# A decoder layer in split-precision matmuls: the first norm's order of work, the queue of the small loads, and attention one block earlier

## The edit

The first norm's root is taken with Sqrt on ACT and a reciprocal on DVE in place of Ln and Exp, and a Sqrt on a constant is put ahead of x. ACT scales both token halves of x, columns 0 to 511 first. TensorE transposes eight column tiles ahead of the first sum, six behind it and two behind the third unit, and the copies out of PSUM are spread in the same way; TensorE's parts of the first quarter of `early` become 1 and 3 in place of 0 and 1. The small loads go from the queue of SP to that of ACT, spread over units 10 to 19, `wgl` at unit 36. The small product of `wgk` moves from `U_GV` to the third quarter of `U_GQK`. The scores and the softmax of block 0 move to the last quarter of `U_GQK`, those of block g + 1 to quarter g of `U_GV`, and the first decays of the recurrent part to its last quarter. The loops over `U_GQK` and `U_GR` are written out. One unit of the merge is copied ahead of the last `yg`.

```diff
-PE_PARTS = ((0, 1), (5, 7), (5, 7), (5, 7), (5, 7), (7,), (7,), (7,))
+PE_PARTS = ((1, 3), (5, 7), (5, 7), (5, 7), (5, 7), (7,), (7,), (7,))
...
-                if q == 1:
-                    sp.dma_start(vrows[0:88, 1, :], rows(conv_b[0], P)).then_inc(vec_in, 16)
-                    sp.dma_start(vrows[88:104, 1, :], rows(g2[0], P)).then_inc(vec_in, 16)
-                    sp.dma_start(vrows[104:112, 1, :], rows(bgk[0], P)).then_inc(vec_in, 16)
-                    sp.dma_start(vrows[112:116, 1, :], rows(ggla[0], P)).then_inc(vec_in, 16)
...
+            act.wait_ge(consts, 1)
+            own(act.activation(eps[:, 1:2], eps[:, 0:1], ACT.Sqrt))
             for t in range(2):
                 act.wait_ge(x_in[t], 16)
                 act.activation(x_junk[:, t], x_tok[:, t], ACT.Square, accum_out=ssq1[:, t:t + 1]).then_inc(xsq_done, 1)
-            act.wait_ge(consts, 1)
             act.wait_ge(xsq_done, 2)
-            rstd_of(rs1[:], ssq1[:], D).then_inc(n1_rstd, 1)
+            act.activation(rs1[:], ssq1[:], ACT.Sqrt, scale=1.0 / D, bias=eps[:, 0:1]).then_inc(n1_root, 1)
             act.wait_ge(n1_rstd, 1)
-            act.activation(x_tok[:, 1], x_tok[:, 1], ACT.Copy, scale=rs1[:, 1:2]).then_inc(xs_act, 1)
-            for n, (dst, src) in enumerate(((xnT[:, 0:4], ps[:, 0]), (xnT[:, 4:8], ps[:, 1]), (xnT[:, 8:12], b56),
-                                            (xnT[:, 12:14], b7.rearrange("p (a t) -> p a t", a=2)),
-                                            (xnT[:, 14:16], ps[:, 0, 0:2]))):
+            for cols in (slice(0, NB), slice(NB, D)):
+                for t in range(2):
+                    act.activation(x_tok[:, t, cols], x_tok[:, t, cols], ACT.Copy, scale=rs1[:, t:t + 1]).then_inc(xs_done, 1)
+
+            def x_from(n):
+
+                b7_pair = b7.rearrange("p (a t) -> p a t", a=2)
+                dst, src = ((xnT[:, 0:4], ps[:, 0]), (xnT[:, 4:8], ps[:, 1]), (xnT[:, 8:12], b56),
+                            (xnT[:, 12:14], b7_pair), (xnT[:, 14:16], b7_pair))[n]
                 act.wait_ge(x_tr, n + 1)
                 act.activation(dst, src, ACT.Copy).then_inc(xnT_ready, 1)
 
...
             def xa_hi(pair):
                 pairs, slot = slice(2 * pair, 2 * pair + 2), slice(2 * (pair % 2), 2 * (pair % 2) + 2)
                 act.wait_ge(col_taken, pair // 2 + 1)
...
-                act.wait_ge(xnT_ready, 5)
+                act.wait_ge(xnT_ready, (1, 2, 3, 5)[pair // 2])
...
+            x_from(0)
+            x_from(1)
+            def vectors(part):
+
...
+                if part == 0:
+                    act.dma_start(vrows[0:88, 1, :], rows(conv_b[0], P)).then_inc(vec_in, 16)
...
             hi(u, 0)
             xa_hi(0)
+            x_from(2)
             xa_hi(1)
             hi(u, 1)
             hi(u, 2)
+            x_from(3)
             for q in range(1, 4):
                 for k in range(6 * q - 3, 6 * q + 3):
                     hi(u, k)
+                    if k in (10, 13, 16):
+                        vectors((k - 10) // 3)
+                    if k == 19:
+                        tables()
+                    if k == 4:
+                        x_from(4)
                 xa_hi(2 * q)
                 xa_hi(2 * q + 1)
             for k in range(21, 26):
...
+            act.dma_start(wgl[:], w_in[0, :, C_GLR:C_GLR + LR].rearrange("(k p) n -> p k n", p=P)).then_inc(misc_in, 16)
...
+            def exps(g, between):
+
+                act.wait_ge(m_ready, g + 1)
+                for t in range(NT):
+                    own(act.activation(p0[:, t], p0[:, t], ACT.Exp, bias=nmx[:, 0, t:t + 1], accum_out=rsum[:, 0, t:t + 1]))
+                hi(*between)
+                for t in range(NT):
+                    own(act.activation(p1[:, t], p1[:, t], ACT.Exp, bias=nmx[:, 1, t:t + 1], accum_out=rsum[:, 1, t:t + 1]))
+                act.activation(esk[:], esk[:], ACT.Exp).then_inc(exped, 1)
+
+            for n in range(4):
+                u = Run(U_GQK + 8 * n)
+                for k in range(AHEAD, 9):
+                    hi(u, k)
+                if n == 2:
                     for m in range(8):
                         act.wait_ge(z_ps, m // 2 * 2 + 2)
                         zp = b56[:, m] if m < 4 else b7[:, (m - 4) * T:(m - 3) * T] if m < 6 else b56[:, m - 6]
                         act.activation(lg[:, m], zp, ACT.Identity, bias=V_BGK[:, m:m + 1]).then_inc(z_sb, 1)
                     act.wait_ge(z_sb, 8)
+                if n == 3:
+                    exps(0, (u, 9))
+                else:
+                    hi(u, 9)
+                hi(u, 10)
+                hi(u, 11)
+
+            for g in range(4):
+                u = Run(U_GV + 8 * g)
...
+                probs_out(g)
...
+                attended_hi(g)
...
+                    exps(g + 1, (u, 9))
+                else:
+                    act.wait_ge(lg_ready, 4)
+                    act.wait_ge(scored, 4)
+                    decays(0)
                     hi(u, 9)
-                for t in range(NT):
-                    own(act.activation(p1[:, t], p1[:, t], ACT.Exp, bias=nmx[:, 1, t:t + 1], accum_out=rsum[:, 1, t:t + 1]))
...
+                if n == GH - 1:
+                    hi(Run(U_MERGE), AHEAD)
...
-            dve.wait_ge(n1_rstd, 1)
-            TS(x_tok[:, 0], x_tok[:, 0], rs1[:, 0:1], None, ALU.mult).then_inc(xs_dve, 1)
+            dve.wait_ge(n1_root, 1)
+            dve.reciprocal(rs1[:], rs1[:]).then_inc(n1_rstd, 1)
...
+            for n in range(4):
+                u = Run(U_GQK + 8 * n)
+                a = Run(4 * n)
+                par = (1 + n) % 2
+                for k in range(AHEAD, 8):
                     lo(u, k)
+                    times_c(a, k - 4, 4 * n + k - 4, first=n == 0 and k == AHEAD, by=mod)
+                if n == 3:
+                    soft_scores(0)
+                lo(u, 8)
+                lo(u, 9)
+                if n == 3:
+                    soft_probs(0)
+                lo(u, 10)
+                lo(u, 11)
+                dve.wait_ge(used, u.at(8))
+                TS(gqk[:, 4 * n:4 * n + 4], ps[:, par], 1.0, None, ALU.mult).then_inc(ps_free[par], 1)
+
+            for g in range(4):
...
+                if g < 3:
+                    soft_scores(g + 1)
+                else:
+                    dve.wait_ge(lg_ready, 4)
+                    dve.wait_ge(scored, 4)
+                    exponents(0)
+                lo(u, 8)
...
+                if g < 3:
+                    soft_probs(g + 1)
+                else:
+                    decayed(0)
...
-            for t in range(2):
-                if t == 0:
-                    pe.wait_ge(xs_dve, 1)
-                else:
-                    pe.wait_ge(xs_act, 1)
-                for kt in range(12):
-                    dst = ps[:, kt // 4, kt % 4] if kt < 8 else b56[:, kt - 8]
-                    f = pe.transpose(dst[:, t * P:(t + 1) * P], x_tok[:, t, kt * P:(kt + 1) * P], ident[:])
-                    if t == 1 and kt in (3, 7, 11):
-                        f.then_inc(x_tr, 1)
-            for kt in range(12, 16):
+
+            def turn_x(kt):
+
+                pe.wait_ge(xs_done, 2 if kt < 4 else 4)
                 if kt == 12:
                     pe.wait_ge(vec_ready, 1)
-                    dst = b7[:, 0:T]
-                elif kt == 13:
-                    dst = b7[:, T:2 * T]
-                else:
-                    pe.wait_ge(xnT_ready, 1)
-                    dst = ps[:, 0, kt - 14]
+                if kt == 14:
+                    pe.wait_ge(xnT_ready, 4)
+                dst = ps[:, kt // 4, kt % 4] if kt < 8 else b56[:, kt - 8] if kt < 12 else b7[:, kt % 2 * T:(kt % 2 + 1) * T]
                 for t in range(2):
                     f = pe.transpose(dst[:, t * P:(t + 1) * P], x_tok[:, t, kt * P:(kt + 1) * P], ident[:])
-                if kt % 2:
+                if kt in (3, 7, 11, 13, 15):
                     f.then_inc(x_tr, 1)
+
+            for kt in range(8):
+                turn_x(kt)
...
-            pe.wait_ge(xnT_ready, 5)
+            for kt in range(8, 14):
+                turn_x(kt)
             for n in range(U_GA3):
                 if n % 3 == 0:
                     pe.wait_ge(xa_ready, n // 3 + 1)
+                if n < 3:
+                    pe.wait_ge(xnT_ready, (3, 1, 2)[n])
                 first_unit(n)
+                if n == 2:
+                    turn_x(14)
+                    turn_x(15)
...
+            for n in range(4):
+                par = (1 + n) % 2
+                u = Run(U_GQK + 8 * n)
+                free(par, (3 + n) // 2 if par == 0 else 1 + n // 2)
+                for k in range(8):
+                    unit(u, k, par, h_hi, h_lo, k == 7)
+                    if n == 2 and k == 4:
+
+                        pe.wait_ge(glrT_sb, 1)
+                        pe.wait_ge(qk_rstd, 3)
+                        pe.wait_ge(ps_free[0], 2)
+                        pe.wait_ge(snk_ready, 1)
```

(213 more changed lines are left out.)

8 lines of the change are left out of this document (removed).

## The computation

```python
c_act = jax.nn.silu(c)
mod = c_act @ w_ada[l] + b_ada[l]                     # 2048 x 12288
shift1, scale1, gate1, shift2, scale2, gate2 = jnp.split(mod, 6, axis=-1)
h = modulate(rms_norm(x, norm1_gain[l]), shift1, scale1)
proj = h @ w_in[l]                                    # 2048 x 11792
aq, ak, av, gq, gk, gv, gr, glr, ga, gb = jnp.split(proj, offsets, axis=-1)
y_attn = sliding_window_attention(aq, ak, av, ...)    # 16 heads on 4, window 128, sinks, bias by distance
gk_log = jax.nn.log_sigmoid(glr @ w_gk_up[l] + b_gk[l]) / 16
y_gla = gated_linear_attention(gq, gk, gv, gk_log, gr, ...)
merged = sigmoid(ga) * (y_attn @ w_branch_attn[l]) + sigmoid(gb) * (y_gla @ w_branch_gla[l])
x = x + gate1 * (merged @ w_out[l])
h2 = modulate(rms_norm(x, norm2_gain[l]), shift2, scale2)
x = x + gate2 * conv_ffn(h2, w_ffn_up[l], ..., w_ffn_down[l])
```

## Where the time went without the edit

| what | before |
|---|---|
| median of 3 runs | 1647.69 us (1647.5 to 1657.55) |
| the profiled execution's own time | 1658.31 us |
| its span in the profile | 1656.4 us |
| TensorE (PE) busy | 1618.6 us, 98% |
| DVE busy / ACT busy | 1180.4 us, 71% / 820.7 us, 50% |
| HBM read, mean rate | 405.23 MB, 248 GB/s |
| mean granted TensorE clock | 0.986 |

### Its profile

One profiled execution on the slowest core, in us unless ns is written; L12 is line 12 of the kernel. 1 busy time (PEld: TensorE's weight loads), 2 busy tenths in 40 slices (PEclk: granted clock), 3 DMA queues, 4 the chain that ended last, 5 costly groups with the idle time before them and its releaser, 6 DMA issues.

```text
span 1656.4 us, 24307 instructions
## 1 busy us (share of the span) xinstructions
PE 1618.6 (98%) x9045; PEld 1399.3 (84%) x9045; DVE 1180.4 (71%) x1299; ACT 820.7 (50%) x973; POOL 32.0 (2%) x36
## 2 busy tenths in 40 slices
PE   6999999999999999999997999999999999999998
PEld 5888989987799988888886888888888888888887
DVE  5678646669778698889785776666666666789453
ACT  5445463366657644344344555545555555433332
POOL 0000001000012100000000000000000000000000
PEclk9999999989899999999999999999999999999999
DMA  9999788756656799999894466666666666899663
GB/s 328 332 347 380 252 252 295 263 165 223 232 185 209 251 349 331 341 324 357 307 338 154 154 189 182 186 189 181 187 186 183 187 188 183 295 377 339 203 204 114
DMA packets 195235, 411.72 MB, mean 249 GB/s; under 512 B 14754, under 2 KB 19406, under 8 KB 194654
## 3 DMA queue, kind: packets, MB, share of 16 engines
q1 hardware_dynamic: 190862, 407.37, 73.7%
q10 hardware_dynamic: 4304, 3.42, 0.8%
HBM read 405.23 MB, written 5.25 MB: 248 GB/s over the span
## 4 chain that ended last, share of the span: by engine, by line
PE 94%; DVE 2%; ACT 2%; DMA 1%; issue 1%; SPq 0%; ACTq 0%; DVEq 0%
PE ps L1402 93%; DMA early<-in_w_ada 1%; ACT w_hi L598 0%; DVE w_lo L924 0%; PE ps L1649 0%; ACT xnT L619 0%; PE ps L1533 0%; PE ps L1745 0%; PE ps L1780 0%; DVE acc L935 0%; ACT p L777 0%; PE ps L1646 0%; DVE colacc L978 0%; ACT p L773 0%; ACT hr L630 0%
## 5 line engine op out<-in xcount | busy, mean ns | idle before, releaser
L598 ACT ACTIVATE w_hi<-stage 128x1024 fp32r<-128x1024 f32 x528 | 556.8, 1058 | 746.3 <-PE ps L1402 713.0
L924 DVE TENSOR_TENSOR w_lo<-stage,w_hi 128x1024 fp32r<-128x1024 f32 x528 | 647.1, 1228 | 363.5 <-ACT w_hi L598 363.0
L1402 PE MATMUL ps<-h,w_hi 128*128 128x512 f32 x1408 | 499.2, 400 | 3.4 <-DVE h L1323 3.4
L1402 PE MATMUL ps<-h,w_lo 128*128 128x256 f32 x1408 | 396.1, 281 | 0.0
L1402 PEld LDWEIGHTS ps<-h,w_hi 128*128 128x128 f32 x1408 | 265.4, 188 | 70.4 <-issue 4.2
L1402 PEld LDWEIGHTS ps<-h,w_lo 128*128 128x128 f32 x1408 | 266.8, 189 | 0.0
L1402 PE MATMUL ps<-h_hi,w_hi 128*128 128x256 f32 x672 | 193.8, 288 | 0.0
L1402 PE MATMUL ps<-h_lo,w_hi 128*128 128x256 f32 x672 | 190.8, 284 | 0.0
L1402 PE MATMUL ps<-h_hi,w_lo 128*128 128x256 f32 x672 | 190.8, 284 | 0.0
L1402 PE MATMUL ps<-w_hi,h_hi 128*128 128x512 f32 (+1 forms) x416 | 168.1, 404 | 3.2 <-DVE h_lo L994 3.2
L1402 PE MATMUL ps<-w_lo,h_hi 128*128 128x512 f32 (+1 forms) x416 | 161.5, 388 | 0.0
(11 more groups left out here) (252 smaller groups left out, 1820.9 us busy)
## 6 DMA issues: line engine op xcount, KB each, us to landing
stage<-in_w_in SPq DMA_DIRECT2D x184, 512.0 KB, 4.0
stage<-in_w_ffn_up SPq DMA_DIRECT2D x176, 512.0 KB, 3.7
ada<-in_w_ada SPq DMA_DIRECT2D x96, 512.0 KB, 5.8
stage<-in_w_ffn_down SPq DMA_DIRECT2D x88, 512.0 KB, 4.6
early<-in_w_ada SPq DMA_DIRECT2D x64, 512.0 KB, 7.5
ada<-in_w_in SPq DMA_DIRECT2D x32, 512.0 KB, 4.7
stage<-in_w_branch_gla SPq DMA_DIRECT2D x32, 512.0 KB, 6.1
stage<-in_w_out SPq DMA_DIRECT2D x32, 512.0 KB, 5.4
```

What stands on the lines that cost most here:

```text
L598: act.activation(w_hi[:, u.slot(k)], stage[:, u.slot(k)], ACT.Copy).then_inc(hi_done, 1)
L924: TT(w_lo[:, u.slot(k)], stage[:, u.slot(k)], w_hi[:, u.slot(k)].bitcast(F32), ALU.subtract).then_inc(lo_done, 1)
L1402: return pe.matmul(out, lhsT, rhs, start=start, stop=stop, skip_group_check=True)
```

## A guess before measuring

TensorE was taken to bound nearly the whole kernel, so gains come only where it idles or runs below full clock. Terms of about 8 + 0.5 + 2 + 0.5 = 11 us gave 1637 us, between 1627 and 1649.

## Timing with the edit

The kernel now needs 0.7% less time.

The changed kernel takes 1637.18 us (median of 13 runs, 1633.08 to 1646.32), the kernel before 1653.01 us on the same chips (13 runs, 1642.63 to 1657.55): a ratio of 0.993 (95% interval 0.9909 to 0.995), that is 11.6 us less.

A forecast was written before the change was run, and what follows sets the result against it.

The forecast's parts named there:

- End of attention, 7 to 8 us: Last block's softmax moved one block ahead: saves TensorE's 3.4 us wait and about 4.5 us of low clock behind it.
- Start, the first product 0.5 to 1 us sooner: Norm ready some 2.5 us sooner, but first product hangs on scale columns at DMA rate: 0.5 to 1 us before 28.97.
- Start, the transposes fill most of the 3.25 us ahead of the first product: At the start, transposes behind the sum were to fill most of TensorE's 3.25 us idle.
- Start, 2 us kept of 6: From 29 to 48 us, 2 us idle and 4 us clock were lost; with DMA full, only 2 us counted as won.
- Small loads hold up the large ones at 40 us: At 40 us, small loads were to no longer hold up large ones; no separate size given.
- The merge unit, up to 1 us: At the merge, the unit copied ahead touches a 1.5 us wait and brings at most 1 us.
- Ends slower through crowding in the recurrent q and k: Softmax and gate input crowded into last quarters delay weight copies: two 4 us stalls plus lower clock, about 1653 us.

## Afterwards

### Why the prediction was right

The forecast was 1637 us; 1637.18 us were measured, and 10.4 to 11.6 us of gain against a sum of 11 us. That the time fits so closely is luck: single runs went from 1633.08 to 1646.32 us, and the three runs of before from which the forecast started had a median of 1647.69 us, the 13 of the comparison one of 1653.01 us. The size of the gain and its main source were right.

The main cause is the one that the forecast named first, attention one block earlier. The last block's softmax is no longer exposed at the end of the recurrent v, TensorE's wait of 3.4 us for it is gone, and 26 us around it run at the full clock where 11 us ran at 0.59 before. With only the later half of the change (attention one block earlier, the small `wgk` product moved, one merge unit copied ahead) the kernel took 7.2 us less, of 10.4 us for the whole change. Both are taken between runs of the same pace, since in every kernel the FFN takes one of two times, about 732 or 741 us. In the traces the stretch from the recurrent q and k to the merge takes 344.7 to 345.7 us in the three with the old end of attention and 335.1 to 336.6 us in the three with the new one.

Point by point:

- **End of attention, 7 to 8 us** (3.4 us of gap and 4.5 us of clock): right in sum, 7.2 us measured (standard error 0.9). That half also moved the small `wgk` product; moved alone, it brought 0.5 us (1.0), so it is not the main source. The low clock came with the gap: in the trace of before it fell at about 445.8 us, while TensorE stood still from 443.44 to 446.87 us. What is less sure is that filling the gap is enough. With one weight unit put into it, a single trace kept the clock at 1.00, but 12 runs gained only 2.8 us (0.7) and their mean clock stayed at 0.989, while the later half of the change raised it to 0.992. The idle time is accounted for. Why the mean clock rises only when the whole block moves stays open. The Trainium skill, in "TensorE: Matmul & The Clock Gate", section "What's actually happening", ties the clock to how busy the engine has been lately and calls its toll run-variable; the runs here agree, for the same kernel's mean clock went from 0.985 to 0.993.
- **Start, the first product 0.5 to 1 us sooner**: under-sized; it came 1.6 us sooner (28.97 to 27.38 us). The step that failed is that the first product hangs on the scale columns, and these on the rate of the DMA. Before, the columns were ready at 26.13 us, but ACT, busy with five copies of `xnT` and the first weights, came to use them only at 26.55 us. DVE's last ten pieces of them ran back to back from 16.52 to 24.62 us, at DVE's own pace. After, DVE begins 2.9 us sooner and does not spend 1.28 us on scaling x, the columns are ready at 24.55 us, and ACT, with two copies ahead in place of five, comes to them at 24.81 us. That the copies leave the path in part was forecast. By these rows both had to move; no run separates them.
- **Start, the transposes fill most of the 3.25 us ahead of the first product**: less than half; 1.85 us of idle time are left.
- **Start, 2 us kept of 6**: right in kind. At 124 us the traces with the new start led by 3.8 us, at the recurrent q and k by 2.6 us, with two loads of weights of 12.8 and 13.4 us in all on the way (6.4 to 12.0 us with the old start). Alone, the start was worth 1.5 us in the runs (0.8), not told apart from nothing by the plain ratio (1.0004, 0.9976 to 1.0032).
- **Small loads hold up the large ones at 40 us**: this step failed. Before, the load that TensorE waited for there was on its way from 35.17 us and landed at 42.88 us, and the first small load was issued only at 40.34 us. With the small loads put back on SP's queue, where they kept it busy for 6.6 us, TensorE did not stop there; this cost 1.0 us at the mark of 124 us, and 1.4 us in the runs (0.8). The stop was 1.1 to 2.0 us in the four traces with the old start and at most 0.7 us in the three with the new one, on whichever queue the small loads were.
- **The merge unit, up to 1 us**: nothing; its wait was 1.5 us before and 1.7 us after, since it is for the diagonal of the gate and not for the unit.
- **Ends slower through crowding in the recurrent q and k**: did not happen; from 228 to 582 us TensorE waited 2.6 us in all, 5.8 us before.

The two halves alone add up to 8.7 us of the 10.4 us; the other 1.7 us are within the errors.

The norm itself did become faster, with its reciprocal done at 12.62 us where its Exp ended at 15.17 us. The two table loads of 1.28 us each between the squares and the root are gone, and one stands ahead of x. The Trainium skill, in "ScalarE: Activation LUTs", section "What ACT_TABLE_LOAD costs", gives 1283 ns for the load, which agrees, and a drain of about 1380 ns with it, which this trace does not show: the Exp before began 0.02 us behind its load, and the load 0.01 us behind the Ln. Hardly anything of these 2.5 us reached the end. ACT, now scaling all of x, was done with it at 16.91 us (17.21 us before), and TensorE transposed x only behind its own sums over `early`, which ended at 19.58 us (18.38 us before).

### What to carry to other kernels

A stage whose last piece is serial on the slower engines cost TensorE twice here, as no weight units were left beside it: the wait of 3.4 us, and the low clock that began with it. Moving the whole chain one block ahead, so that each softmax runs under a later block's weights, took away both. A faster scalar step at the start is worth nothing by itself until it is the last input to arrive; look for the ones that are, here ACT's copies ahead of the first weights and the columns summed by DVE. When single runs scatter by more than the change, read fixed marks of the program in several traces, and see whether the run's clock and a long unchanged stretch explain the scatter.

### What the runs showed of the hardware

The FFN, the same instructions in every kernel here, took one of two times. The chain of waits of the kernel before, and that of the later half alone:

```profile
909.83 740.97 PE ps L1402 x3874
```

```profile
897.69 732.73 PE ps L1425 x3874
```

Both show a granted clock of 1.00 from 1000 to 1600 us and no wait; a pair of matmuls takes about 0.352 us in the first and 0.346 us in the second. What sets the pace was not tried.

The clock also fell where TensorE was not idle. In the stretch of the `wgk` product, whose 16 matmuls contract over 16 rows, TensorE was busy 15.00 of 15.00 us at a mean clock of 0.66 with the product at its old place, and 12.00 of 12.00 us at 0.73 with it moved; the old place then showed 1.00.
